# Hybrid decoder layer: the last 25 sample sums move from VectorE to TensorE, and half of the sample heads are searched early

## Chip, cores, metric

One core of a Trainium2 chip runs the whole layer. The metric is the device time of one execution in microseconds. The kernel works in float32 throughout.

## The reference, cut to what matters

The layer takes 256 prompt tokens and 64 sample tokens (8 sequences of 8). After an S5 branch and an attention branch (before the part concerned here), both are merged, projected, normalised, and sent through a PEER expert mixer, with a second norm:

```python
merged = sigmoid(gate_s) * (ssm_out @ w_branch_ssm) + sigmoid(gate_a) * (attn_out @ w_branch_attn)
h = _layer_norm(ALPHA * x + merged @ w_out, ln1_g, ln1_b)
# _peer, for each token, 8 heads:
q = h @ w_q                                  # 8 heads x 2 halves x 128
s1, s2 = q[..., 0, :] @ k1.T, q[..., 1, :] @ k2.T        # 128 sub keys each
v1, i1 = top_k(s1, 16); v2, i2 = top_k(s2, 16)
top, pos = top_k(v1[:, None] + v2[None, :], 16)          # of 256 pairs
eidx = 128 * i1 + i2 of the 16 best pairs; gate = softmax(top)
act = gelu(h . peer_u[eidx])                 # 16384 x 2048 table, one row per token, head, place
f = sum over 128 (head, place) of gate * act * peer_v[eidx]
y = _layer_norm(ALPHA * h + f, ln2_g, ln2_b)
```

For the 64 sample tokens, the half of the heads with its own partition of the 128 is handled side by side: partition t holds heads 0 to 3 of token t, partition 64 + t heads 4 to 7. So a sample token's expert sum is 64 rows deep (`EA`, 4 pairs of heads of 16 places), and the two partitions of a token are added at the end by `pairs`, a 128x64 matrix of two identities stacked.

## The kernel before

Each engine has its own program, in order, with semaphores between them. The parts that matter here, in order of time:

**The sample tokens' products.** `sample_product` streams weights of 1 MB per chunk through four ring slots (SyncE issues a chunk when `used` shows a slot free) and multiplies each by `halves` (L807): four matmuls with a stationary tile of 64 columns, the left and right 1024 output columns going to the lower and upper 64 partitions of a bank. The last such product is the expert query (`A_Q`, 16 chunks). ScalarE then copies the queries out of PSUM, TensorE turns them (L823), ScalarE stages them, TensorE takes the sub-key scores of both groups of four (L850), ScalarE stages them (`sx_a`, semaphore `a_sx`). VectorE's `sample_topk(0)` searches the first pair of heads (L1626 to L1661) and GpSimd begins to gather rows.

**The merge** (`merge_tile`, 16 tiles, three weight chunks each): TensorE forms gates and branches, ScalarE takes the sigmoid, VectorE multiplies and adds (L1729, L1730). Tile i needs VectorE's product i - 2. Behind each product VectorE does `sample_steps(i)`: the searches of the other head pairs (i = 1, 2, 3), then the dots of table `A_DOTS` (L1692, a u row against h) and the additions of table `A_ADDS` (L1706, `acc_a += weight * v row`). GpSimd issues one indirect DMA for each row (L1322), 128 x 8 KB, in the same order; there are four buffers for u (`URING`) and four for v (`VA`).

**The output product** (16 tiles, one chunk each): VectorE adds each to the residual (L1735), followed by `sample_steps(16 + i)`. Before TensorE starts it, all 16 merge products must be there.

**The prompt tokens' norm.** TensorE forms the mean over all features by a matrix of ones (L892); VectorE subtracts it (L1746), ScalarE squares, TensorE sums the squares (L897), VectorE and ScalarE take the root, VectorE scales (L1758), ScalarE applies gain and bias (L1198), TensorE turns h into token rows (L908). The 20 additions left by the tables stand in VectorE's program at three places: 3 ahead of the centring, 3 ahead of the variance, 14 behind the scaling:

```python
REST = [V_TO[-1], V_TO[-1] + 3, V_TO[-1] + 6, EA]
...
for e in range(REST[2], EA):
    sample_add(e)
```

**The prompt tokens' queries** (16 tiles, L532 again) and their sub-key scores (L918); VectorE searches the heads one by one (`tile_topk`), starting with head 0 as soon as its two columns of scores are staged (L1216) and VectorE has come to it. From then on GpSimd gathers the prompt tokens' u rows (L1366), VectorE takes dots (L1768), and after two heads v rows are gathered too and TensorE sums them with diagonal matrices (L958, `diag`, built by L1782). The sample tokens' sum is finished by two `halves`, of `adiag` with h and of `pairs` with `acc_a`, once the queries are done. Two prompt tiles of 8 heads of 16 places make 256 u rows and 256 v rows. The DMA queue of GpSimd carries the gathers, the one of SyncE the weights; both use the same 16 DMA engines.

## Time and profile before

| | before |
|---|---|
| median of 3 runs | 2716.46 us |
| lowest, highest | 2712.96, 2722.33 us |
| profiled execution, its time | 2715.4 us |
| its span, first to last instruction | 2713.6 us |
| mean granted TensorE clock | 0.943 |
| TensorE matmul busy | 2216.9 us (82%) |
| TensorE weight load busy | 1307.4 us (48%) |
| VectorE busy | 1526.3 us (56%) |
| GpSimd busy | 945.5 us (35%) |
| ScalarE busy | 198.6 us (7%) |
| DMA | 959.31 MB, mean 354 GB/s |
| chain that ended last | DMA 44%, PE 26%, DVE 12%, issue 12%, POOL 6% |

In the rows PE is TensorE's matmuls, PEld its weight loads, DVE VectorE, ACT ScalarE, POOL GpSimd, SPq the DMA issues of SyncE. L12 is line 12 of the kernel.
### The profile page before, as it was taken

The page shows a single profiled execution, that of the slowest core. Times are in us where ns is not written, and L with a number is a line of the kernel's source. Part 1 is how long each engine was busy: PE and PEld are TensorE (multiplying, and loading weights), DVE is VectorE, ACT ScalarE, POOL GpSimd, SP SyncE. Part 2 cuts the span into 40 slices and gives each one's busy share as a digit, 9 for nine tenths or more (in the row PEclk, how much of TensorE's full clock was granted, in tenths as well). Part 3 has the DMA queues.
Part 4 walks back from the last instruction along what each step waited for, and adds up shares of the span by engine and source line. Part 5 has one row for each costly group of instructions (what it writes and reads, how often), then busy time and mean ns, then how long its engine had stood idle before and what let it go on. Part 6 is the DMA issues. An engine that isn't in the chain of part 4 may idle for free.

```text
span 2713.6 us, 26266 instructions
## 1 busy us (share of the span) xinstructions
PE 2216.9 (82%) x9018; PEld 1307.4 (48%) x9018; DVE 1526.3 (56%) x2405; ACT 198.6 (7%) x375; POOL 945.5 (35%) x892
## 2 busy tenths in 40 slices
PE   8999999977779999797893777777777877777888
PEld 6666577741228888685782223333322333322333
DVE  7799820200015756767768565566666666666544
ACT  0111120300000100000201000000000000000000
POOL 0111111110002333432336445555544655544542
PEclk9999999989999999898896899999999999999999
DMA  5222376879997999999788999999999999999997
GB/s 206 101 103 101 111 295 259 320 276 420 378 380 307 393 422 422 421 422 401 310 350 317 422 421 422 422 421 422 422 422 422 418 421 416 422 422 422 422 385 304
DMA packets 138501, 959.31 MB, mean 354 GB/s; under 512 B 16448, under 2 KB 19264, under 8 KB 27840
## 3 DMA queue, kind: packets, MB, share of 16 engines
q0 software_dynamic: 101376, 725.66, 65.0%
q1 hardware_dynamic: 37056, 232.72, 21.6%
q8 instruction: 44, 0.72, 0.1%
q14 instruction: 25, 0.20, 0.0%
HBM read 950.42 MB, written 6.85 MB: 353 GB/s over the span
## 4 chain that ended last, share of the span: by engine, by line
DMA 44%; PE 26%; DVE 12%; issue 12%; POOL 6%; SPq 0%; ACT 0%; POOLq 0%; DVEq 0%; ACTq 0%
DMA arena<-in_peer_u,arena 27%; DMA arena<-in_peer_v,arena 9%; PE ps L560 7%; PE ps L958 7%; PE ps L532 6%; DMA arena<-in_w 5%; POOL arena L1366 4%; PE ps L807 2%; DMA arena<-in_cache 2%; DVE arena L1768 1%; DVE arena L1692 1%; POOL arena L1322 1%; PE ps L699 1%; DVE arena L1706 1%; PE ps L580 1%
## 5 line engine op out<-in xcount | busy, mean ns | idle before, releaser
L958 PE MATMUL ps<-arena 128*128 128x512 f32 x1984 | 919.3, 616 | 286.8 <-DVE arena L1782 279.0
L1768 DVE CUSTOM_DVE_ANT_0 arena<-arena 128x2048 f32<-128x2048 f32 x256 | 587.6, 2297 | 416.0 <-DMA arena<-in_peer_u,arena 414.2
L958 PEld LDWEIGHTS ps<-arena 128*128 128x128 f32 x1984 | 378.2, 197 | 827.9 <-issue 827.7
L532 PE MATMUL ps<-arena 128*128 128x256 f32 (+1 forms) x2944 | 676.4, 391 | 25.8 <-DVE arena L1730 21.7
L532 PEld LDWEIGHTS ps<-arena 128*128 128x128 f32 x2944 | 559.1, 191 | 133.4 <-issue 28.4
L1366 POOL DMA_INDIRECT arena<-in_peer_u,arena x256 | 323.5, 1264 | 502.6 <-DVE arena L1768 436.0
L1366 POOL DMA_INDIRECT arena<-in_peer_v,arena x256 | 296.7, 1159 | 126.5 <-issue 73.5
L1322 POOL DMA_INDIRECT arena<-in_peer_u,arena x64 | 95.0, 1484 | 415.4 <-DVE arena L1661 248.2
L560 PE MATMUL ps<-arena 128*128 128x320 f32 x768 | 216.3, 437 | 0.0
L807 PE MATMUL ps<-arena 128*64 128x512 f32 (+1 forms) x624 | 155.0, 626 | 50.4 <-DMA arena<-in_w 48.0
L1706 DVE SCALAR_TENSOR_TENSOR arena<-arena 128x2048 f32<-128x2048 f32 x63 | 148.1, 2351 | 76.0 <-DMA arena<-in_peer_v,arena 73.8
L1692 DVE CUSTOM_DVE_ANT_0 arena<-arena 128x2048 f32<-128x2048 f32 x64 | 145.8, 2290 | 63.9 <-DMA arena<-in_peer_u,arena 63.8
L560 PEld LDWEIGHTS ps<-arena 128*128 128x128 f32 x768 | 142.7, 190 | 69.4 <-issue 14.8
L1322 POOL DMA_INDIRECT arena<-in_peer_v,arena x64 | 93.6, 1463 | 155.8 <-DVE arena L1706 137.4
L807 PEld LDWEIGHTS ps<-arena 128*64 128x64 f32 (+1 forms) x624 | 40.6, 141 | 162.6 <-DMA arena<-in_w 102.9
L1228 ACT ACT_TABLE_LOAD x16 | 20.5, 1283 | 1113.9 <-DVE arena L1768 1113.9
L1297 POOL DMA_DIRECT2D arena<-in_cache x64 | 34.1, 534 | 151.4 <-PE ps L699 146.7
L1267 POOL COPY arena<-arena 128x18 f32 x32 | 7.1, 222 | 222.3 <-DVE arena L1481 222.3
L547 PE MATMUL ps<-arena 128*128 128x320 f32 x256 | 71.1, 442 | 7.3 <-DMA arena<-in_w 7.3
L1355 POOL COPY arena<-arena 128x8 int32 (+1 forms) x64 | 61.8, 965 | 30.9 <-DVE arena L1661 23.5
L1782 DVE TENSOR_SCALAR arena<-arena 128x128 f32<-128x128 f32 x256 | 72.1, 281 | 0.3
L699 PE MATMUL ps<-arena 128*32 128x128 f32 x1664 | 56.9, 291 | 15.1 <-DMA arena<-in_cache 15.1
(251 smaller groups left out, 1214.8 us busy)
## 6 DMA issues: line engine op xcount, KB each, us to landing
arena<-in_w SPq DMA_DIRECT2D x204, 1024.0 KB, 7.8
arena<-in_cache POOLq DMA_DIRECT2D x48, 768.0 KB, 8.6
arena<-in_cache POOLq DMA_DIRECT2D x16, 1024.0 KB, 6.6
arena<-in_peer_u,arena POOLq DMA_INDIRECT x320, 16.2
arena<-in_peer_v,arena POOLq DMA_INDIRECT x320, 17.4
out_kv<-arena SPq DMA_DIRECT2D x4, 960.0 KB, 11.3
arena<-in_xT SPq DMA_DIRECT2D x4, 640.0 KB, 7.7
arena<-in_ln SPq DMA_DIRECT2D x2, 1024.0 KB, 15.1
```

The costliest lines, as they stand in the source:

```text
L532: ins = pe.matmul(out, lhs(k), rhs(k), start=(k == 0), stop=(k == n - 1))
L547: ins = pe.matmul(ps[:, n % 2, 0:T], slot(n % RING)[:, t, :], xT[:, t, :], start=(t == 0), stop=(t == KT - 1))
L560: ins = pe.matmul(ps[:, n % 2, 0:T], s[:, t, :], xT[:, t, :], start=(t == 0), stop=(t == KT - 1))
L699: ins = pe.matmul(ps[32 * lane:32 * lane + 32, 6, at:at + P], window(lane, b, g, c), tile_[:, lane, blk - c0, :], start=(lo == 0 and n == ...
L807: ins = pe.matmul(ps[c * SAMPLE:(c + 1) * SAMPLE, bank + b, :], lhs, chunk[:, c * HALF + b * 512:c * HALF + (b + 1) * 512], start=first, s ...
L958: ins = pe.matmul(ps[:, b0 + q, :], diag[:, e % DIAGS, :], vb[v][:, q * 512:(q + 1) * 512], start=False, stop=True, skip_group_check=True)
L1322: pool.indirect_dma_start(buf, None, A[table], off).then_inc(sem_, 16)
L1366: pool.indirect_dma_start(bufs_[s], None, A[table], off).then_inc(sems[s], 16)
L1692: dve.tensor_tensor_reduce(ub[k], ub[k], htok_a, 1.0, 0.0, ALU.mult, ALU.add, act_a[:, e:e + 1]).then_inc(ua_used, 1)
L1706: STT(acc_a, vb[k], wgt_a[:, e:e + 1], acc_a, ALU.mult, ALU.add).then_inc(va_used, 1)
L1768: dve.tensor_tensor_reduce(ub[k], ub[k], htok[a], 1.0, 0.0, ALU.mult, ALU.add, act_[:, place, e:e + 1]).then_inc(u_used, 1)
L1782: TS(diag[:, e % DIAGS, :], ident, wgt[:, e:e + 1], None, ALU.mult).then_inc(dg_ready, 1)
```

## The change

It has two halves.

*Early search.* The query weights of the sample tokens are laid out anew, so that chunks 0 to 7 hold the output columns of bank 0 for all 16 row blocks (two row blocks per chunk) and chunks 8 to 15 those of bank 1. TensorE turns and scores the first half between chunks 8 and 10. VectorE searches pair 0 then, takes six dots (`A_PRE`), searches pair 1, and only then enters the merge; pairs 2 and 3 follow at steps 0 and 1. The tables `A_DOTS` and `A_ADDS` are new: after merge step 14, 49 dots and 29 additions are done instead of 46 and 25, and after the output product 39 additions instead of 44.

*Sums on TensorE.* The last 25 rows of v (39 to 63) are not added by VectorE. VectorE scales `pairs` by the row's weights, one 128x64 tile for each row, into the four buffers of `diag`. TensorE multiplies it with the gathered row by `halves` into banks 6 and 7 of PSUM: 4 rows behind the mean, 4 behind the variance, 17 behind the transposes and ahead of the queries. The v buffer is released by TensorE. The final two `halves` add to the same banks, the transposes use banks 0 to 3.

```diff
-A_DOTS = [3, 4, 4, 5, 5] + [3, 2] * 5 + [3] + [1] * 15 + [0]
-A_ADDS = [0] * 5 + [2, 3] * 5 + [2] + [1] * 15 + [2]
-U_TO = [sum(A_DOTS[:i + 1]) for i in range(SLOTS_B)]
+A_PRE = 6
+QPARTS = KT // 2
+A_DOTS = [4, 4, 4, 3, 3] + [3, 2] * 5 + [3] + [1] * 12 + [0] * 4
+A_ADDS = [0, 0, 0, 2, 2] + [2, 3] * 5 + [2] + [0, 1] * 8 + []
+U_TO = [A_PRE + sum(A_DOTS[:i + 1]) for i in range(SLOTS_B)]
...
-REST = [V_TO[-1], V_TO[-1] + 3, V_TO[-1] + 6, EA]
+N_ADDS = V_TO[-1]
+REST = [N_ADDS, N_ADDS + 4, N_ADDS + 8, EA]
...
-            sample_product(A_Q, KT, 6, lambda t: hT_a[:, t, :])
-            pe.wait_ge(a_q, 1)
-            sample_turned(2, q_a)
+            def query_chunk(t):
+                n = N_GLU + A_Q + t
+                b, k = t // QPARTS, n % RING
+                pe.wait_ge(wsem[k], 16 * (n // RING + 1))
+                for kk in range(2):
+                    row = 2 * (t % QPARTS) + kk
+                    for c in range(2):
+                        at = (2 * kk + c) * 512
+                        ins = pe.matmul(ps[c * SAMPLE:(c + 1) * SAMPLE, 6 + b, :], hT_a[:, row, :],
+                                        ring[:, k, at:at + 512], start=(row == 0), stop=True, skip_group_check=True)
+                ins.then_inc(used, 1)
...
+            for t in range(KT):
+                query_chunk(t)
+                if t == QPARTS:
+                    query_turned(0)
+                if t == QPARTS + 1:
+                    query_scores(0)
+            query_turned(1)
+            query_scores(1)
             pe.wait_ge(a_sx, 2)
...
+            def pair_sums(c):
+                for e in range(REST[c], REST[c + 1]):
+                    k = e % VA
+                    pe.wait_ge(a_pairs, e - N_ADDS + 1)
+                    pe.wait_ge(vsem[k], 16 * (e // VA + 1))
+                    halves(6, diag[:, e % DIAGS, 0:SAMPLE], vb[k], e == N_ADDS).then_inc(va_used, 1)
+            pe.wait_ge(va_used, N_ADDS)
+            pair_sums(0)
...
             ins.then_inc(var_done, 1)
+            pair_sums(1)
...
-                        ins = pe.transpose(ps[:, 4 + n % 4, t * P:(t + 1) * P],
+                        ins = pe.transpose(ps[:, n % 4, t * P:(t + 1) * P],
                                            xT[:, 4 * q + t, a * P:(a + 1) * P], ident)
                     ins.then_inc(ht_done, 1)
+            pair_sums(2)
+            pe.wait_ge(ht_ready, 4 * PT)
...
-            pe.wait_ge(a_summed, 1)
-            halves(4, adiag[0:SAMPLE, 0:SAMPLE], htok_a[0:SAMPLE, :], True)
-            halves(4, pairs, acc_a, False).then_inc(a_f, 1)
+            halves(6, adiag[0:SAMPLE, 0:SAMPLE], htok_a[0:SAMPLE, :], False)
+            halves(6, pairs, acc_a, False).then_inc(a_f, 1)
...
             def sample_v(e):
+                if e == 0:
+                    pool.wait_ge(a_sx, 2)
                 if e >= VA:
                     pool.wait_ge(va_used, e - VA + 1)
...
-            pool.wait_ge(a_sx, 2)
+            for e in range(A_PRE):
+                sample_u(e)
...
             sample_topk(0)
+            for e in range(A_PRE):
+                sample_dot(e)
+            sample_topk(1)
             for i in range(KT):
...
             def rest_of_sum(c):
                 for e in range(REST[c], REST[c + 1]):
-                    sample_add(e)
+                    if e % PTOP == 0:
+                        head_weights(e // PTOP)
+                    if e >= N_ADDS + DIAGS:
+                        dve.wait_ge(va_used, e - DIAGS + 1)
+                    TS(diag[:, e % DIAGS, 0:SAMPLE], pairs, wgt_a[:, e:e + 1], None, ALU.mult).then_inc(a_pairs, 1)
...
-            for e in range(REST[2], EA):
-                sample_add(e)
-            dve.wait_ge(va_used, EA)
-            dve.sem_inc(a_summed, 1)
+            rest_of_sum(2)
```

How the order moves is seen best at two places. TensorE, from the mean to the start of the query loop, before and then with the change (here a matmul is one row entry, and L810 is `halves` in the changed file):

```order
L892 MATMUL ps<-arena 128x256 x16
L897 MATMUL ps<-arena 128x256 x16
L908 MATMUL ps<-arena 128x128 x32
L922 UNCONDITIONAL_BRANCH
L922 ISA
```

```order
L922 MATMUL ps<-arena 128x256 x16
L810 MATMUL ps<-arena 64x512 x16
L938 MATMUL ps<-arena 128x256 x16
L810 MATMUL ps<-arena 64x512 x16
L950 MATMUL ps<-arena 128x128 x32
L810 MATMUL ps<-arena 64x512 x68
L967 UNCONDITIONAL_BRANCH
```

Between the mean, the variance, the transposes and the queries there are now 4, 4 and 17 rows' sums of four matmuls each.

VectorE, from the last residuals (L1735, in the changed file L1788) to the first copy of the first prompt search (L1626, L1672), before and then with the change (L1706 is an addition, L1797 a scaled `pairs`):

```order
L1735 SCALAR_TENSOR_TENSOR arena<-arena,ps 128x256
L1706 SCALAR_TENSOR_TENSOR arena<-arena 128x2048 x5
L1746 TENSOR_TENSOR arena<-arena,ps 128x4x256 x4
L1706 SCALAR_TENSOR_TENSOR arena<-arena 128x2048
L1701 TENSOR_TENSOR arena<-arena 128x16
L1706 SCALAR_TENSOR_TENSOR arena<-arena 128x2048 x2
L1749 TENSOR_SCALAR arena<-ps 128x256
...
L1758 TENSOR_TENSOR arena<-arena 128x4x256 x4
L1706 SCALAR_TENSOR_TENSOR arena<-arena 128x2048 x14
L1626 COPY arena<-arena 128x256
```

```order
L1788 SCALAR_TENSOR_TENSOR arena<-arena,ps 128x256 x2
L1756 SCALAR_TENSOR_TENSOR arena<-arena 128x2048
L1797 TENSOR_SCALAR arena<-arena 128x64 x4
L1803 TENSOR_TENSOR arena<-arena,ps 128x4x256 x4
L1797 TENSOR_SCALAR arena<-arena 128x64 x4
L1806 TENSOR_SCALAR arena<-ps 128x256
...
L1815 TENSOR_TENSOR arena<-arena 128x4x256 x4
L1797 TENSOR_SCALAR arena<-arena 128x64
L1745 TENSOR_TENSOR arena<-arena 128x16
L1797 TENSOR_SCALAR arena<-arena 128x64 x16
L1672 COPY arena<-arena 128x256
```

22 additions of a whole row (2 of them still of the table) become one addition and 25 scalings of a small tile; the wait for a gathered row has gone from VectorE's program to TensorE's.

## Rows read from the trace of the kernel before

**Rows 1.** Page, part 2: span in 40 equal slices, rate of the DMA engines.
```profile
GB/s 206 101 103 101 111 295 259 320 276 420 378 380 307 393 422 422 421 422 401 310 350 317 422 421 422 422 421 422 422 422 422 418 421 416 422 422 422 422 385 304
```

**Rows 2.** Windows: stretch, length, busy (x instructions) of PE, PEld, DVE, ACT, POOL, clock, DMA, GB/s.
```profile
784.00:812.00 28.00, 22.52 (x96) 5.61 (x92) 0.00 (x0) 0.00 (x0) 0.00 (x0) 1.00 1.01 425
812.00:950.00 138.00, 135.56 (x638) 119.05 (x637) 90.12 (x200) 14.37 (x19) 42.03 (x29) 1.00 0.89 351
950.00:1144.00 194.00, 173.38 (x798) 150.69 (x796) 122.27 (x94) 9.44 (x13) 68.97 (x49) 0.97 1.01 422
1145.00:1257.00 112.00, 111.95 (x512) 98.37 (x513) 76.32 (x62) 0.22 (x1) 40.23 (x31) 0.99 1.01 422
1300.00:1307.00 7.00, 3.11 (x14) 2.72 (x15) 6.93 (x7) 5.24 (x11) 0.00 (x0) 0.50 0.47 194
```

**Rows 3.** Timeline: the last two merge products, the first output tile.
```profile
1126.87 0.42 DVE L1730 TENSOR_TENSOR arena<-arena 128x256 f32<-128x256 f32 x1
...
1144.30 0.43 DVE L1730 TENSOR_TENSOR arena<-arena 128x256 f32<-128x256 f32 x1
...
1145.05 112.20 PE L532 MATMUL ps<-arena 128*128 128x256 f32 x512 [18.33 <-DVE arena L1730]
```

**Rows 4.** Timeline: end of the output product, last residual, TensorE's mean.
```profile
1257.09 5.34 PE L892 MATMUL ps<-arena 128*128 128x256 f32 x24
...
1271.31 0.41 DVE L1735 SCALAR_TENSOR_TENSOR arena<-arena,ps 128x256 f32<-128x256 f32 x1
```

**Rows 5.** Timeline: first prompt head's scores out, its search begins.
```profile
1336.50 0.38 ACT L1216 ACTIVATE arena<-ps 128x256 f32 x1 [6.69 <-PE ps L918]
1352.58 0.29 DVE L1626 COPY arena<-arena 128x256 f32<-128x256 f32 x1
```

**Rows 6.** Timeline: TensorE's last chunk of the sample query product.
```profile
810.39 1.94 PE L807 MATMUL ps<-arena 128*64 128x512 f32 x8 [0.55 <-DMA arena<-in_w]
```

**Rows 7.** Timeline, 812 to 832: start, length, engine, line, operation, idle before it and releaser.
```profile
816.75 0.29 DVE L1626 COPY arena<-arena 128x256 f32<-128x256 f32 x1 [45.11 <-ACT arena L1167]
817.89 142.28 PE L532 MATMUL ps<-arena 128*128 128x256 f32 x658 [0.98 <-ACT arena L1167]
827.52 1.00 POOL L1322 DMA_INDIRECT arena<-in_peer_u,arena  x1 [248.20 <-DVE arena L1661]
```

**Rows 8.** Timeline: from the variance to the first query matmul.
```profile
1296.10 0.42 DVE L1749 TENSOR_SCALAR arena<-ps 128x256 f32<-128x256 f32 x1
1301.76 7.98 ACT L1198 ACTIVATE arena<-arena 128x256 f32<-128x256 f32 x16 [3.00 <-DVE arena L1758]
1303.89 3.94 PE L908 MATMUL ps<-arena 128*128 128x128 f32 x16 [7.83 <-ACT arena L1198]
1313.80 14.69 PE L532 MATMUL ps<-arena 128*128 128x256 f32 x64
```

**Rows 9.** Timeline: first prompt gather's issue, the dot that waits for it.
```profile
1363.72 0.96 POOL L1366 DMA_INDIRECT arena<-in_peer_u,arena  x1 [0.83 <-POOL arena L1355]
1369.14 2.29 DVE L1768 CUSTOM_DVE_ANT_0 arena<-arena 128x2048 f32<-128x2048 f32 x1 [6.70 <-DMA arena<-in_peer_u,arena]
```

**Rows 10.** Page, part 5: groups by line, x count, busy us, mean ns.
```profile
L1706 DVE SCALAR_TENSOR_TENSOR arena<-arena 128x2048 f32<-128x2048 f32 x63 | 148.1, 2351 | 76.0 <-DMA arena<-in_peer_v,arena 73.8
L1782 DVE TENSOR_SCALAR arena<-arena 128x128 f32<-128x128 f32 x256 | 72.1, 281 | 0.3
```

**Rows 11.** Timeline: the last query weight tile's issue, VectorE's next batch of dots.
```profile
1404.82 0.33 SPq L430 DMA_DIRECT2D arena<-in_w  x1
1408.41 2.29 DVE L1768 CUSTOM_DVE_ANT_0 arena<-arena 128x2048 f32<-128x2048 f32 x1
```

**Rows 12.** Timeline: gather issues on GpSimd, while VectorE adds and while it is idle.
```profile
1305.05 9.71 DVE L1706 SCALAR_TENSOR_TENSOR arena<-arena 128x2048 f32<-128x2048 f32 x4
1307.66 3.00 POOL L1322 DMA_INDIRECT arena<-in_peer_v,arena  x1 [9.63 <-DVE arena L1706]
1338.23 0.94 POOL L1322 DMA_INDIRECT arena<-in_peer_v,arena  x1 [3.10 <-DVE arena L1706]
```

More of the change, by code:

```diff
@@ L842, in _, with query_turned, query_scores @@
             pe.wait_ge(a_tr, 4)
-            sample_product(A_Q, KT, 6, lambda t: hT_a[:, t, :])
-            pe.wait_ge(a_q, 1)
-            sample_turned(2, q_a)
-            pe.wait_ge(peer_in, 2 * 16)
-            for b in range(2):
+            def query_chunk(t):
[9 more added lines that the diff above has]
+                ins.then_inc(used, 1)
+            def query_turned(b):
+                pe.wait_ge(a_q, b + 1)
+                for t in range(4):
+                    ins = pe.transpose(ps[:, 2 + b, t * P:(t + 1) * P], q_a[:, (4 * b + t) * P:(4 * b + t + 1) * P], ident)
+                ins.then_inc(a_t, 1)
+            def query_scores(b):
+                pe.wait_ge(peer_in, 2 * 16)
                 pe.wait_ge(a_tr, 5 + b)
@@ L1164, in _ @@
                                ACT.Copy).then_inc(a_tr, 1)
-            for b in range(2):
                 act.wait_ge(a_sxd, b + 1)
@@ L1908, in lay_out @@
     lo = WS + 3 * NHEAD * HD
-    rows = (x["w_in"][:, lo:lo + D], x["w_in"][:, lo + D:], x["w_branch_ssm"], x["w_branch_attn"], x["w_out"],
-            x["peer_w_q"])
+    w_q = x["peer_w_q"].reshape(QPARTS, 2, P, 2, 2, 512).transpose(4, 0, 2, 1, 3, 5)
+    rows = (x["w_in"][:, lo:lo + D], x["w_in"][:, lo + D:], x["w_branch_ssm"], x["w_branch_attn"], x["w_out"], w_q)
     parts = (np.stack(order), glu, *rows, np.stack([gs, ga, branch], axis=1), tiles_of(x["w_out"], KT, P),
```

32 lines of the change are left out of this document (17 added, 15 removed).

## The prediction

> **What bounds the kernel now.** I first read the page's forty slices [rows 1]: from slice 15 on the DMA rate stands near 422 GB/s, with one gap in slices 19 to 22 (401, 310, 350, 317). One row of an expert table is 8 KB per partition, 1.05 MB per gather, so at 422 GB/s a gather takes 2.485 us of all DMA engines. Next I read the windows [rows 2]. They show in turn: the sample tokens' query weights at the DMA limit (425 GB/s), the first 138 us of the merge with spare DMA (351), and the rest of the merge and the output product at the limit (422 each). After about 1500 us the slices show 422 again nearly to the end: there the kernel is 512 gathers at the DMA rate, and nothing in the change touches those. So **the time moves by as much as the first search of the prompt tokens moves**, corrected for what lies between it and the steady part. All times below are on the profiled execution's clock.
>
> Three waits matter before that search. (1) The last merge product comes out of VectorE at 1144.30, 17.4 us after the one before it, and TensorE had been waiting 18.33 us for it [rows 3]. VectorE was late because it waited for gathered rows while DMA ran at its limit. (2) TensorE finishes the 16 output tiles and starts the mean at 1257.09, but the last residual comes at 1271.31 [rows 4], since VectorE is again behind with gathers. (3) The scores of the first prompt head are ready at 1336.9, and VectorE begins to search them only at 1352.58 [rows 5], because the 20 sample additions left over come first. The new order bears on (2) and (3).
>
> **The first half of the change: early search.** The query product now makes its eight column groups in two halves. It has the same weights, bytes and matmuls, so its 28 us at 425 GB/s stay. The first half's transposes and scores fit into TensorE's gaps there (a chunk is 1.94 us of every 2.49, [rows 6]). The scores of two heads come about 17 us earlier, and the first gather, issued at 827.52 now [rows 7], should go at about 810.5. The merge starts some 2 us earlier than 817.89, but that is hidden, since TensorE waits for VectorE at the merge's end anyway. On GpSimd's queue the wait for the second scores moves from the first u row to the first v row, where it is long over: nothing.
>
> What does 17 us of earlier gathers buy? From 812 to 950 the DMA engines left (422 - 351) GB/s x 138 us = 9.8 MB unused, 9.3 gathers or 23.2 us of them [rows 2]. Against this the new table asks for more before the last merge product: 49 dots and 29 additions instead of 46 and 25, which is 7 more gathers, 17.4 us. And not all of the unused time can be filled: four u buffers cover 10 us, and two searches of some 10 us each ([rows 7], copy to first gather) now stand almost back to back ahead of the merge's first steps. Following the dots one by one with 2.3 us each and DMA shared equally with the weight stream, I find about 5 us of idle DMA in the second of them and 2.7 us in the third, 7.7 in all. The output product then starts 17.4 - 23.2 + 7.7 = **+1.9 us later**. Bounds: -5.8 if no DMA time is lost, +7 if 13 us are. I take the value between, because the trace before loses time at each such search too.
>
> The output product itself stays 112 us: now at 422 GB/s [rows 2], afterwards with 36 transfers (16 weight tiles, 20 rows) instead of 48, some 90 us of DMA. TensorE ran through it without a gap, so what is taken out of it saves nothing there; it is only postponed. What they do buy is VectorE on time: the last residual should follow the last tile at once. Wait (2) goes.
>
> **The second half: 25 sums on TensorE.** Counted from E, the end of the last output tile (1257.09 now): the mean's 32 matmul passes take 7.1 (5.34 for 24, [rows 4]). The four pair sums behind it take 1.94 each, the price of a chunk of the same shape [rows 6]: E+14.9. The fourth's row is fetched after the last addition and lands by E+9, so it is covered. The variance takes 7.1 with the clock kept up: E+22.0. From the variance to the first normalised tile 5.7, to the first transpose 2.1, and to the first query matmul 9.9 [rows 8]; the next four pair sums fit into the first two of these: E+39.7. So far this is 17 us earlier than now.
>
> Then come **17 pair sums ahead of the queries on TensorE's queue**, and only four rows can wait in buffers. Row 51 is not asked for before row 47 is used, E+41.6; it lands 5.4 us after its issue, as the first row into idle DMA does [rows 9], at E+47.3. Twelve more at 2.485 (ring of four, a turn of 1.9 + 0.3 + 5.4 us is under four transfers) end at E+77.1, and with the last sum the queries begin at E+79.1. The first head's scores need 23.1 us more (1313.80 to 1336.9, [rows 5, 8]): E+102.2. Now the search begins at 1352.58, E+95.5. That is **+6.7 us**, bounds +3 (sums somewhat under 1.94 us where they run together, and landings a little quicker) and +10 (some issues stretched, below). VectorE's side, a 128x64 scaling, is under the 0.28 us of a 128x128 one [rows 10], hidden under the gathers. The two half-megabyte loads on SP's queue fall behind the transposes and are done before row 51. The removed additions, 20 x 2.35 us on VectorE [rows 10], stood ahead of wait (3); they are gone, but what is late next is TensorE.
>
> Last, the queries' weights. They run until 1404.82 now, before VectorE starts the second batch of dots at 1408.41 [rows 11]. Afterwards the queries start some 24 us later and the search only 8.6, so two more weight tiles, 5.0 us of DMA, fall among those dots, which wait for DMA after almost each. I take **+4.0**, bounds 0 and +5.
>
> Sum: 1.9 + 6.7 + 4.0 = +12.6 us on the 2715.4 us of the profiled execution, **2728**. The median of the runs is 2716.5, one microsecond above it, which I leave in the rounding. Bounds: 2713 to 2737.
>
> **Two rules weighed.** A row lands 5.4 us after its issue into idle DMA [rows 9]. The Trainium skill, DMA: Bandwidth & Descriptors, section "Anatomy of one DMA — SWDGE (gpsimd) path", fits about 2.0 us plus the bytes at 436 GB/s, an estimate of 4.4 us here; by it the sum would be 1.0 us smaller. A gather's issue on GpSimd took 3.00 us while VectorE ran additions and 0.94 when VectorE was idle [rows 12]; I book no gain, since 2.485 us of transfer cover either in a steady train. The Trainium skill, SBUF — State Buffer, section "Who interferes with whom", speaks against this change: a scaling by a scalar may hold the port that GpSimd writes descriptors with, for its whole length, while additions of two SBUF tensors take only the read side; by it the removed additions were harmless and the new scalings would add an estimated 13 x 0.2 = 2.6 us to the train. The rows on the additions do not fit it.
>
> **Rivals.** *A, no change to be measured*: the holes in the early merge fill up (-5.8), and the weights' contention is absorbed: -5.8 + 6.7 + 0 = +1, 2716. For it: four more rows can be in flight early. Against it: the back-to-back searches. 16%.
> *B, faster*: what held VectorE in the merge is not the DMA rate but the turn-round of four buffers. Then earlier dots let the merge run at TensorE's pace, wait (1) goes too (-18), and the sum is -18 + 6.7 + 4.0 = -7, up to -12 with the contention absorbed: about 2706. It decides if the 131 transfers due between 812 and the last product (78 gathers, 52 weight tiles, one in flight) need not take 2.485 us each. Against it: 422 GB/s and a full DMA share over 194 us [rows 2]. 14%.
> *C, slower still*: TensorE's clock. In the transposes TensorE idles much, and the granted clock was 0.50 there, the 1.2 GHz level [rows 2]; pair sums with DMA waits between them might stay at it. A sum then takes twice as long, over 3.4 us, more than its transfer: 17 x 1.0 us above the train, and after it slow queries; about +28 with the rest, 2743. Against it: the sample query chunks have the same shape and gaps, and the granted clock there was 1.00 [rows 2, 6]. The Trainium skill, TensorE: Matmul & The Clock Gate, section "HAM oscillation — how this bites in real kernels", shows matmul bursts with DMA waits between them falling back to half rate. 8%.
>
> **Numbers.** A measurement of this kernel tells about 0.3% (8 us) from no change. The main case has 62%: with +5 to +22 it lies mostly beyond 8 us, so 48 points are slower and 14 no change. With A's 16 the same is 30%, with C's 8 slower is 56%, B gives 14% faster. The range 2713 to 2743 leaves out B and little above.
>
> **What would show it.** In the profile after: first sample gather near 810; last merge product at 1143 to 1150; the last residual within a microsecond of the last tile; an idle TensorE between pair sums, waiting for in_peer_v, for some 30 us after the transposes; first query matmul near 1338 instead of 1313.8; the first prompt search within 2 us of its scores, near 1361. The prediction is wrong if the last merge product comes near 1127, or if the pair sums after the transposes end before 1325.

## The result and the profile after

| | before | changed |
|---|---|---|
| median (runs) | 2715.71 us (6) | 2734.83 us (6) |
| lowest, highest | 2712.88, 2722.33 us | 2728.45, 2741.18 us |
| profiled execution, its span | 2715.4, 2713.6 us | 2741.18, 2739.4 us |
| TensorE matmul, VectorE, GpSimd busy | 2216.9, 1526.3, 945.5 us | 2265.7, 1473.6, 924.6 us |
| first prompt search begins | 1352.58 | 1369.92 |

The ratio of changed to before is 1.0063, 95% interval 1.0044 to 1.0082: **19 us slower** by the medians, where +12 was forecast. The profiled execution of the changed kernel is the slowest of its six, so a second one was taken later; that run is among the experiments.

VectorE does 53 us less, as its additions are gone, and the kernel is slower: its busy time was not what bound it. The slices of the page show where DMA time went (rate in 40 slices, 68.5 us each; before in [rows 1]):
```profile
GB/s 204 100 102 100 118 309 258 319 290 416 380 378 349 406 422 422 421 422 275 254 339 308 417 421 414 421 420 421 422 422 422 418 422 422 422 422 422 421 384 303
```
Slice 13 has risen (307 to 349), and slices 19 to 22 have fallen from 401, 310, 350, 317 to 275, 254, 339, 308. The windows show the same by stage (columns as in [rows 2]): the early merge is fuller, its second part is 8 us longer at the same 422 GB/s, the output product has spare DMA, and so has the train of rows behind it:
```profile
812.00:950.00 138.00, 132.29 (x615) 114.57 (x612) 91.50 (x170) 12.86 (x17) 45.13 (x33) 1.00 0.92 378
950.00:1152.00 202.00, 177.76 (x813) 153.28 (x811) 129.07 (x99) 9.66 (x14) 69.49 (x50) 0.96 1.01 422
1153.00:1266.00 113.00, 112.84 (x514) 99.08 (x515) 60.13 (x56) 0.22 (x1) 33.17 (x22) 0.98 0.93 376
1305.00:1347.00 42.00, 32.72 (x136) 9.60 (x134) 3.30 (x13) 0.43 (x1) 12.17 (x13) 0.97 0.82 329
```
VectorE's timeline has the last two merge products (L1783, against [rows 3]) and the last residual (L1788, against [rows 4]). The last product is 8.1 us later than before, the residual only 0.2 us behind the end of the last tile at 1265.65:
```profile
1134.03 0.43 DVE L1783 TENSOR_TENSOR arena<-arena 128x256 f32<-128x256 f32 x1
...
1152.41 0.42 DVE L1783 TENSOR_TENSOR arena<-arena 128x256 f32<-128x256 f32 x1
...
1265.85 0.42 DVE L1788 SCALAR_TENSOR_TENSOR arena<-arena,ps 128x256 f32<-128x256 f32 x1 [6.49 <-PE ps L535]
```
TensorE's timeline from there on: 16 output tiles, mean (L922), 4 sums (L810), variance (L938), 4 sums, transposes (L950), 17 sums, queries (L535):
```profile
1153.16 112.66 PE L535 MATMUL ps<-arena 128*128 128x256 f32 x512 [19.28 <-DVE arena L1783]
1265.65 7.07 PE L922 MATMUL ps<-arena 128*128 128x256 f32 x32
1272.65 7.09 PE L810 MATMUL ps<-arena 128*64 128x512 f32 x32
1279.67 7.17 PE L938 MATMUL ps<-arena 128*128 128x256 f32 x32
1286.77 7.09 PE L810 MATMUL ps<-arena 128*64 128x512 f32 x32
...
1304.72 8.29 PE L810 MATMUL ps<-arena 128*64 128x512 f32 x32
1313.87 1.94 PE L810 MATMUL ps<-arena 128*64 128x512 f32 x8 [0.85 <-DMA arena<-in_peer_v,arena]
1317.75 1.94 PE L810 MATMUL ps<-arena 128*64 128x512 f32 x8 [1.94 <-DMA arena<-in_peer_v,arena]
1320.21 1.94 PE L810 MATMUL ps<-arena 128*64 128x512 f32 x8 [0.53 <-DMA arena<-in_peer_v,arena]
...
1345.54 1.94 PE L810 MATMUL ps<-arena 128*64 128x512 f32 x8 [0.52 <-DMA arena<-in_peer_v,arena]
1347.41 14.08 PE L535 MATMUL ps<-arena 128*128 128x256 f32 x64
```
The starts between 1317.75 and 1345.54 are 2.45 to 2.50 us apart, but for one row that comes 0.7 us late (steps of 3.16 and 2.31): a sum takes 1.94 us and TensorE then idles 0.5 us until the next row lands. That is a train at DMA's rate, in front of the queries. Behind it stand the first search and the end of VectorE's wait for the scores (against [rows 5]):
```profile
1369.50 0.38 ACT L1259 ACTIVATE arena<-ps 128x256 f32 x1 [6.70 <-PE ps L963]
...
1369.92 0.30 DVE L1672 COPY arena<-arena 128x256 f32<-128x256 f32 x1 [32.56 <-ACT arena L1259]
```
VectorE, which went straight from additions into the search before, now stands idle 32.56 us ahead of it.

### The profile page after: what moved, and what is told of

Its sections match the earlier page's. It is cut to its first block, busy times and chain, and to the rows that moved or that the text cites. A ratio compares the mean times of both kernels' runs of the same rounds, so it can differ in the third digit from the quotient of the medians.

```text
span 2739.4 us, 26667 instructions
## 1 busy us (share of the span) xinstructions
PE 2265.7 (83%) x9218; PEld 1318.7 (48%) x9218; DVE 1473.6 (54%) x2405; ACT 198.9 (7%) x376; POOL 924.6 (34%) x892
## 4 chain that ended last, share of the span: by engine, by line
DMA 39%; PE 29%; issue 12%; DVE 12%; POOL 6%; ACT 1%; SPq 0%; POOLq 0%; DVEq 0%; ACTq 0%
DMA arena<-in_peer_u,arena 27%; PE ps L535 9%; PE ps L563 7%; PE ps L1002 6%; DMA arena<-in_peer_v,arena 4%; DMA arena<-in_w 4%; POOL arena L1412 4%; DMA arena<-in_cache 2%; PE ps L810 2%; DVE arena L1822 2%; POOL arena L1365 1%; DVE arena L1738 1%; PE ps L702 1%; PE ps L583 1%; POOL arena L1401 1%
## 5 line engine op out<-in xcount | busy, mean ns | idle before, releaser
L535 PE MATMUL ps<-arena 128*128 128x256 f32 (+1 forms) x2944 | 677.2, 391 | 31.3 <-DVE arena L1783 28.7
L535 PEld LDWEIGHTS ps<-arena 128*128 128x128 f32 x2944 | 557.7, 191 | 141.6 <-issue 27.9
L1412 POOL DMA_INDIRECT arena<-in_peer_v,arena x256 | 298.7, 1167 | 132.3 <-issue 81.2
L810 PE MATMUL ps<-arena 128*64 128x512 f32 (+1 forms) x696 | 171.3, 624 | 52.6 <-DMA arena<-in_w 41.6
L1365 POOL DMA_INDIRECT arena<-in_peer_v,arena x64 | 77.3, 1208 | 167.6 <-DVE arena L1756 111.0
L810 PEld LDWEIGHTS ps<-arena 128*64 128x64 f32 (+1 forms) x696 | 46.7, 141 | 173.9 <-DMA arena<-in_w 86.7
L1756 DVE SCALAR_TENSOR_TENSOR arena<-arena 128x2048 f32<-128x2048 f32 x38 | 89.3, 2350 | 41.5 <-DMA arena<-in_peer_v,arena 39.0
## 6 DMA issues: line engine op xcount, KB each, us to landing
out_kv<-arena SPq DMA_DIRECT2D x4, 960.0 KB, 11.3
```

The costliest lines, as they stand in the source:

```text
L535: ins = pe.matmul(out, lhs(k), rhs(k), start=(k == 0), stop=(k == n - 1))
L810: ins = pe.matmul(ps[c * SAMPLE:(c + 1) * SAMPLE, bank + b, :], lhs, chunk[:, c * HALF + b * 512:c * HALF + (b + 1) * 512], start=first, s ...
L1365: pool.indirect_dma_start(buf, None, A[table], off).then_inc(sem_, 16)
L1412: pool.indirect_dma_start(bufs_[s], None, A[table], off).then_inc(sems[s], 16)
L1756: STT(acc_a, vb[k], wgt_a[:, e:e + 1], acc_a, ALU.mult, ALU.add).then_inc(va_used, 1)
```

## The experiments

Four milestones serve for all of them: E, the end of the last output tile; S, the start of the first prompt search; the third prompt search; and the span's end, always 1259 to 1264 us behind that third search. Each kernel was timed beside the kernel before, whose median was 2716.9 to 2717.3 us in these comparisons. E, S and the third search are read from one profiled execution of each kernel, so small differences between them also hold the chance of that execution.

| kernel | median, us | ratio to before, 95% | E | S | third search |
|---|---|---|---|---|---|
| before | 2715.7 | | 1257.1 | 1352.6 | 1451.5 |
| changed | 2734.8 | 1.0044 to 1.0082 | 1265.7 | 1369.9 | 1475.8 |
| changed, again | 2738.3 | 1.0064 to 1.0095 | 1265.7 | 1368.1 | 1468.1 |
| sums alone | 2731.2 | 1.0031 to 1.0057 | 1257.4 | 1365.8 | 1466.8 |
| search alone | 2723.9 | 1.0008 to 1.0027 | 1262.9 | 1360.7 | 1464.3 |
| searches spread | 2727.4 | 1.0025 to 1.0051 | 1257.7 | 1360.6 | 1463.2 |
| old counts | 2716.5 | 0.9991 to 1.0012 | 1248.4 | 1355.6 | 1456.5 |
| sums between queries | 2715.8 | 0.9984 to 1.0002 | 1262.5 | 1346.6 | 1450.7 |
| sums behind first scores | 2710.1 | 0.9970 to 0.9987 | 1260.6 | 1337.3 | 1445.8 |
| old counts, between | 2708.8 | 0.9957 to 0.9978 | 1242.0 | 1338.3 | 1445.8 |
| forty additions | 2694.0 | 0.9904 to 0.9938 | 1243.5 | 1326.5 | 1432.4 |
| forty additions, spread | 2693.5 | 0.9896 to 0.9926 | 1242.1 | 1328.8 | 1435.9 |
| before, thin weights | 2702.7 | 0.9938 to 0.9963 | 1258.6 | 1350.4 | 1447.9 |
| changed, thin weights | 2725.3 | 1.0020 to 1.0039 | 1260.6 | 1366.9 | 1459.0 |

**One half alone: the sums.**
```diff
--- before, with pair_sums, head_weights and rest_of_sum of the change
-REST = [V_TO[-1], V_TO[-1] + 3, V_TO[-1] + 6, EA]
+REST = [N_ADDS, N_ADDS + 4, N_ADDS + 8, EA]     # N_ADDS = 44: 4, 4 and 12 sums
```

> The kernel before, with the last 20 sample sums on TensorE (4 behind the mean, 4 behind the variance, 12 behind the transposes) and nothing of the early search. My theory, that the change's cost is made of more gathers before the last merge product, of a train of 17 instead of 12 rows before the queries, and of query weights that fall among the first dots: last merge product at 1144 as before, last residual still near 1271, queries start near 1333 (12 rows: 4 from buffers, one at 5.7 us, seven at 2.49), first prompt search near 1356 (3 us later than before), weights among the dots another 5: 2723 us, 2715 to 2729, some 12 below the changed kernel. Rival, that TensorE's sums cost by themselves (each a serial turn of wait, sum and next issue) and the early search nothing: 2733 or more, like the changed kernel.

Measured: 2731.2 us, 8 above my number, outside my range (to 2729) and nearer to the rival's. The merge is as before, and the train is 12 rows long; but the queries start at 1343.32 and not at 1333. TensorE's timeline shows why (L893 mean, L808 sums, L909 variance):
```profile
1257.42 5.34 PE L893 MATMUL ps<-arena 128*128 128x256 f32 x24
1270.86 3.78 PE L893 MATMUL ps<-arena 128*128 128x256 f32 x8 [8.10 <-DVE arena L1752]
1275.79 1.94 PE L808 MATMUL ps<-arena 128*64 128x512 f32 x8 [1.15 <-DVE arena L1761]
...
1285.52 3.48 PE L808 MATMUL ps<-arena 128*64 128x512 f32 x8 [2.31 <-DMA arena<-in_peer_v,arena]
1288.93 7.17 PE L909 MATMUL ps<-arena 128*128 128x256 f32 x32
```
The late last residual (wait (2) of the prediction) is still there, 8.1 us, and the four sums behind the mean wait another 5.1 us, 2.7 of them for rows and 2.4 for VectorE (L1761). The fourth of them takes 3.48 us instead of 1.94, because the granted clock has fallen to 0.55 there, near the 1.2 GHz level. This is rival C's mechanism, for one sum (columns as in [rows 2]):
```profile
1285.50:1289.00 3.50, 3.48 (x9) 0.91 (x9) 0.00 (x0) 0.00 (x0) 0.00 (x0) 0.55 0.98 410
```
Before, the late residual was hidden: the first scores were ready 15.7 us before VectorE came to them [rows 5], more than the 9.35 us that TensorE had waited. With the sums on TensorE the path to the first search runs over TensorE, and every wait in front of it counts. So the sums cost 14 us by themselves, by where they stand and by what they wait for, and not, as the rival has it, by a serial turn: in the train the steps are 2.48 us, DMA's rate.

**The other half alone: the search.**
```diff
--- changed
-REST = [N_ADDS, N_ADDS + 4, N_ADDS + 8, EA]
+REST = [N_ADDS, N_ADDS + 3, N_ADDS + 6, EA]     # 25 sample_add on VectorE, no pair_sums
```

> The changed kernel with its last 25 additions back on VectorE (3, 3 and 19), the early search kept. My theory: last merge product near 1152 as in the changed kernel, last tile near 1266 with the last residual right behind it; VectorE then needs for 25 additions what it needed for 20 (81 us from the last residual to the first prompt search) plus 5 x 2.49, so the first search comes near 1360, 10 us before the changed kernel's and 7 after the kernel before's, and the query weights are in by then: about 2724 us, 2718 to 2732. Rival, that the sums on TensorE are the half that helps: the search no earlier than 1370 and 2735 us or more.

Measured: 2723.9 us, first search at 1360.65, both as my theory had them. The halves cost 14.2 and 6.9 us, 21 together, and the whole change 19 to 21. That they add up is in part chance: the sums alone pay for the late residual with a train of 12 rows, the whole change has no late residual and a train of 17, and at the first search the halves are 13.2 and 8.1 us late where the whole change is 17.3 and 15.5.

**Idle DMA in the merge.**
```diff
--- changed
-            sample_topk(1)                          # ahead of the merge
...
-                if i < PAIRED - 2:
-                    sample_topk(i + 2)
+                if 1 <= i < PAIRED:
+                    sample_topk(i)
...
-A_ADDS = [0, 0, 0, 2, 2] + [2, 3] * 5 + [2] + [0, 1] * 8 + []
+A_ADDS = [0] * 5 + [3, 3] * 4 + [2, 3] + [2] + [0, 1] * 8 + []
```

> The changed kernel with the second to fourth search of the sample heads put back behind merge steps 1 to 3 (and additions from step 5 on), so that no two searches stand back to back; the counts before the last merge product are the same 49 dots and 31 additions in the table. My theory, that searches back to back empty the four u buffers and leave DMA idle (14.4 us of transfers between 812 and 950, where I had forecast 7.7): the idle time falls to 5 to 9 us, last merge product near 1145, 2727 to 2731 us, 4 to 8 below the changed kernel. Rival, that the idle time belongs to the number of searches and not to their places: last merge product at 1150 to 1153 and 2732 or more.

Measured: 2727.4 us, in my range. The window of 812 to 950 has 399 GB/s instead of 378:
```profile
812.00:950.00 138.00, 137.02 (x638) 120.59 (x639) 96.91 (x177) 10.38 (x14) 41.74 (x33) 1.00 0.99 399
```
That is 138 x (422 - 399) / 422 = 7.5 us of idle DMA against 14.4. So the idle time hangs on where the searches stand. The last merge product moved from 1152.4 to 1143.4, but 3.1 us of that lie ahead of the merge: this execution came to it earlier. The table has all kernels, with the working of the prediction: start of the output product = 1145.05 + 17.4 for the seven gathers more (none in the kernels with the merge of before or the old counts) - 23.2 + idle DMA. Its last two columns count instead from the start of the last sample query chunk (810.39 before, [rows 6]).

| kernel | GB/s, 812 to 950 | idle, us | start by the sum | start seen | last query chunk | from it to the start |
|---|---|---|---|---|---|---|
| before | 351 | 23.2 | | 1145.1 | 810.4 | 334.7 |
| sums alone | 352 | 22.9 | 1144.8 | 1145.0 | 810.9 | 334.0 |
| before, thin weights | 351 | 23.2 | 1145.1 | 1145.8 | 812.4 | 333.4 |
| changed | 378 | 14.4 | 1153.7 | 1153.2 | 811.0 | 342.2 |
| changed, again | 382 | 13.1 | 1152.4 | 1152.2 | 810.8 | 341.4 |
| changed, thin weights | 381 | 13.4 | 1152.7 | 1147.9 | 806.1 | 341.7 |
| sums between queries | 383 | 12.8 | 1152.1 | 1150.4 | 809.6 | 340.8 |
| sums behind first scores | 386 | 11.8 | 1151.1 | 1147.2 | 807.7 | 339.5 |
| search alone | 388 | 11.1 | 1150.4 | 1149.9 | 810.6 | 339.3 |
| searches spread | 399 | 7.5 | 1146.8 | 1144.2 | 807.8 | 336.4 |
| old counts | 379 | 14.1 | 1136.0 | 1135.0 | 812.0 | 323.0 |
| old counts, between | 382 | 13.1 | 1135.0 | 1129.8 | 808.4 | 321.4 |
| forty additions | 383 | 12.8 | 1134.7 | 1130.9 | 809.9 | 321.0 |
| forty additions, spread | 388 | 11.1 | 1133.0 | 1129.0 | 811.0 | 318.0 |

The sum misses by up to 5.2 us, and part of that is not of the merge: the executions come to it between 806.1 and 812.4. Counted from the last query chunk, the same merge takes the same time within 3 us: 333.4 to 334.7 in three executions with the merge of before, 339.3 to 342.2 in six with the changed one, 321.0 to 323.0 in three with the old counts. By the means, seven gathers more cost 19.1 us (17.4 at DMA's rate), the early search at equal counts gives 12.2, and spreading the searches gives 4.5 in the changed kernel.

**Fewer transfers before the last product.**
```diff
--- changed
-A_DOTS = [4, 4, 4, 3, 3] + [3, 2] * 5 + [3] + [1] * 12 + [0] * 4
-A_ADDS = [0, 0, 0, 2, 2] + [2, 3] * 5 + [2] + [0, 1] * 8 + []
+A_DOTS = [3] * 5 + [3, 2] * 5 + [3] + [1] * 15 + [0]
+A_ADDS = [0] * 5 + [2, 3] * 5 + [2] + [1] * 15 + [2]
```

> The changed kernel with the early search kept but with as many dots and additions behind each step of the merge as in the kernel before (44 additions on VectorE, 20 sums on TensorE, 12 of them behind the transposes). My theory, that the number of transfers before the last merge product sets when it comes: 7 gathers less are 17 us less, last merge product at 1135 to 1140 instead of 1152, output tiles end near 1250, first search near 1344 (12 rows instead of 17), and 2705 to 2716 us. Rival, that DMA time which the back-to-back searches leave idle is not made good, or that VectorE is then late with the additions in the output product: last merge product above 1145 and 2720 or more.

Measured: 2716.5 us, just above my range. The last merge product comes at 1134.21, a little before my 1135 to 1140, the output product starts at 1134.97, and E is 1248.35, 17.3 us before the changed kernel's. That this is so near to seven gathers at 2.485 us (17.4) is chance; by the table it is 19.1. But S came at 1355.6 and not at 1344, because with 48 transfers in the output product the last residual is late again, and the four sums behind the mean then wait another 4.4 us:
```profile
1248.35 5.34 PE L922 MATMUL ps<-arena 128*128 128x256 f32 x24
1262.66 3.78 PE L922 MATMUL ps<-arena 128*128 128x256 f32 x8 [8.97 <-DVE arena L1788]
```
So it was not the early search that took wait (2) away in the changed kernel, but the 12 rows fewer in the output product, seven of them moved ahead of it and five behind it.

**The train out of the queries' way.** Here the change's queue order on TensorE is put to the test.
```diff
--- changed, TensorE's queue; each scaled matrix has a buffer of its own
-            pair_sums(2)
+            pair_rows(REST[2], REST[2] + 4)
...
                    if k:
                        subkey_scores(i, k - 1)
+                    lo = REST[2] + 4 + 4 * (i * RING + k)
+                    pair_rows(min(lo, EA), min(lo + 4, EA))
```

> The changed kernel with its last 17 sums no longer in one piece ahead of the queries, but 4 ahead of them and up to 4 behind each query tile (each scaled matrix has its own buffer; GpSimd waits for the last sums only where it takes the buffers over). My theory, that TensorE's queue order puts a train of rows at DMA's rate and then the queries' 22 us one behind the other on the path: the two now overlap, the first prompt search comes near 1354 instead of 1370, and the time falls by 10 to 18 us against the changed kernel, to 2717 to 2725. Rival, that DMA is the limit there in any case and the rows and the query weights just share it: the search above 1365 and 2731 or more.

Measured: 2715.8 us, 19 below the changed kernel and a little better than my range. S moved from 1369.9 to 1346.6; 3.1 us of that stand ahead of E, and from E to S it is 84.1 us instead of 104.3. In TensorE's timeline (L819 sums, L544 queries, L975 scores) no sum waits for a row any more; the rows come in while TensorE works on a query tile:
```profile
1301.61 8.12 PE L819 MATMUL ps<-arena 128*64 128x512 f32 x32
1309.66 7.17 PE L544 MATMUL ps<-arena 128*128 128x256 f32 x32
1316.76 7.09 PE L819 MATMUL ps<-arena 128*64 128x512 f32 x32
1323.78 7.17 PE L544 MATMUL ps<-arena 128*128 128x256 f32 x32
1330.79 0.61 PE L975 MATMUL ps<-arena 128*128 128x128 f32 x4
```
The next kernel takes the four leading sums away too.
```diff
--- sums between queries
-            pair_rows(REST[2], REST[2] + 4)
+Q_SUMS = [4, 4, 9]      # sums behind query tile 0, 1, 2
```

> As the kernel with the sums between the query tiles, but with none ahead of the first query tile: 4 behind each of the first two tiles, the last 9 behind the third, when the first head's scores are out. My theory, that each sum ahead of those scores costs TensorE's 1.77 us: four fewer, so the first prompt search comes 7 us earlier, near 1339.5, and the time is 2709 to 2713 us. Rival, that the first u row of the prompt is bound by GpSimd's queue, where the last sample rows stand ahead of it and wait for sums that now come later: its issue stays near 1357 and the time at 2715 or more.

Measured: 2710.1 us, S at 1337.26. From E to S it is 76.7 us, 7.4 less than with the four leading sums, as my theory has it. The first prompt row is issued at 1348.88, 11.6 us behind S, against 11.1 to 11.3 in the kernel before, the changed one and the last one: GpSimd's queue, the rival, did not hold it.

**Both together, then the residual.**
```diff
--- old counts, and Q_SUMS = [4, 4, 4]
+                    pair_rows(lo, lo + Q_SUMS[i * RING + k])
```

> The kernel with the old counts, its 12 late sums now behind the first three query tiles, four each. My theory: the fewer gathers before the last merge product (17 us) and the overlap of rows and queries (14 us at the first search) come from different places and add up: output tiles end near 1248, the last residual still 9 us late, first prompt search near 1341, 2701 to 2708 us. Rival, that the queries' weights and the dots then want DMA at once, so the dots lose what the search gains: 2712 or more.

Measured: 2708.8 us, S at 1338.25, 3 us earlier than expected; the time is just above my range. The two gains do not add up: E is 18.6 us earlier than in the kernel with the sums behind the first scores, but the time only 1.4 us less. TensorE waits 10.2 us for the last residual, and S is no earlier.
```diff
--- the same with
-A_ADDS = [0] * 5 + [2, 3] * 5 + [2] + [1] * 15 + [2]
+A_ADDS = [0] * 5 + [2, 3] * 5 + [2] + [1] * 13 + [0] * 3      # Q_SUMS = [4, 4, 8]
```

> The same with 40 instead of 44 additions on VectorE: the four taken out stood in the output product, whose 48 transfers at 2.485 us are 119 us against TensorE's 112. 16 sums stand behind the first three query tiles (4, 4, 8). My theory: with 44 transfers the rows no longer hold VectorE back, the last residual comes with the last tile (1248), the idle 9 us of TensorE go, first prompt search near 1326 to 1332, 2692 to 2700 us. Rival, that the four rows more behind it take back what is won (2.485 us each, on GpSimd's queue ahead of the prompt's rows): 2703 or more.

Measured: 2694.0 us, ratio 0.9921 (0.9904 to 0.9938): **23 us faster than before and 41 faster than the changed kernel**, with the same two ideas, other counts and the sums behind the query tiles. S is 1326.46, in my range, though the last residual does not quite come with the last tile. The waits of TensorE from 1100 to 1340 name what is left; the wait for the residual (L933) is 3.5 us instead of 10.2, and the wait for the last merge product (L546) 10.3 instead of the changed kernel's 19.3:
```profile
PE ps L546 <- DVE arena L1798: 10.3, 1, 10.3
PE ps L933 <- DVE arena L1803: 3.5, 1, 3.5
PE ps L964 <- ACT arena L1264: 3.4, 1, 3.4
PE ps L821 <- DMA arena<-in_peer_v,arena: 3.0, 1, 3.0
```
No kernel joined the early search and these counts with the last additions left on VectorE, so what the sums on TensorE are worth in this kernel is not measured. The spread searches were then added to it, by the edit shown above.

> The kernel with 40 additions and the sums between the query tiles, and the sample heads' searches put back behind merge steps 1 to 3. My theory, that the gain from the spread searches (7 us, shown on the changed kernel) comes from the merge and adds to the rest: last merge product near 1126 instead of 1132, 2685 to 2689 us. Rival, that at these smaller counts the merge is held by TensorE's pace or by the four u buffers rather than by the DMA time lost early: unchanged, 2692 to 2696.

Measured: 2693.5 us, no gain. The rival has the number, but not the reason: the merge does get faster, 318.0 us from the last query chunk instead of 321.0 to 323.0, and TensorE's wait for the last merge product falls from 10.3 to 7.6. But the wait for the last residual grows from 3.5 to 5.2 (mean interrupted until 1252.59 against 1252.30). What was won at one place was waited for at the next.

**The changed kernel again.** The same code.

> The changed kernel itself once more, for a second profiled execution: its first was the slowest of its six (2741.2), and the last merge product came at 1152.4 there, but at 1149.9 and 1150.4 in two kernels that are the same up to that point. My theory, that some 3 us of the difference between forecast and profile are chance of that execution in the merge: median 2731 to 2736, last merge product at 1149 to 1151, third search 103 to 106 us behind the first. Rival, that the lateness belongs to the kernel: last product at 1152 or later and 2736 or more.

Measured: 2738.3 us, the last merge product at 1151.44 and the output product starting at 1152.19. The median is the rival's, and so is the merge: counted from the last query chunk, it takes 341.4 us here and 342.2 in the first execution, and 339.3 to 341.7 in the four other executions with the same merge. Only how early an execution comes to the merge is chance. What differed most between the two profiled executions, 10.2 us in span, lay behind the first search: 100.1 us from the first to the third instead of 105.8.

**Weights among the first dots.**
```diff
--- before, and changed: the prompt queries' last 12 weight tiles
-            stream(N_OUT + RING, N_ALL)
+            stream(N_OUT + RING, N_ALL, WSLOT // 8)     # columns loaded of each tile
```

> The kernel before, with only the first eighth of each of the prompt queries' last 12 weight tiles loaded (the rest of those tiles keeps what was in the buffer, so the later heads' queries are other numbers; instruction counts stay). Both theories: 12 x 7/8 x 2.485 = 26 us less DMA between 1322 and 1408, of which only what falls among the first dots is on the path: faster by 5 to 12 us. It is the base for the same edit on the changed kernel.

> The same cut of the prompt queries' last 12 weight tiles on the changed kernel. My theory, that two more tiles fall among the first dots because the queries start 24 to 34 us later and the search only 9 to 17 (forecast +4.0 us, bounds 0 and +5; the stretch from first to third search was 100 to 106 us against 98.9): this kernel gains 3 to 6 us more by the cut than the kernel before does. Rival, that the weights cost both kernels the same and the longer stretch has another cause (the moments at which GpSimd builds its lists between the gathers): both gain the same within 1.5 us, and the stretch stays 2 us or more longer than in the cut kernel before.

Measured: before with thin weights 2702.7 us, ratio 0.9951 (0.9938 to 0.9963); changed with thin weights 2725.3 us, ratio 1.0029 (1.0020 to 1.0039). The cut is worth 0.49% to the kernel before, 14 us, where I had expected 5 to 12, and 0.34 to 0.50% to the changed one (from 1.0063 and 1.0079). So the medians do not show that the changed kernel gains 3 to 6 us more by it. By the four intervals the difference of the two gains is estimated at -2 us, give or take 5, so 3 us are not excluded either.

The profiled executions say something else. The two more tiles are there: between the first and the third search the queue of the weights moves 8.39 MB in the kernel before and 10.49 MB in both executions of the changed one. From the first to the second search the cut takes 5.7 us in the kernel before (46.1 to 40.4) and 5.6 to 8.0 in the changed one (44.7 and 47.1 to 39.1). From the first to the third it takes 1.3 us in the kernel before (98.9 to 97.6, in the slowest of its six runs) and 8 to 14 in the changed one (100.1 and 105.8 to 92.1). One execution of each can't decide between this and the medians. What makes the stretch from second to third search 52.9 us in one execution and 58.7 in another stays open.

## Why the prediction was right, and where it was not

The direction and the range were right: 12.6 us more were forecast, and 19 came. The median of 2734.8 lies near the upper one of the bounds 2713 and 2737, the second one, 2738.3, just beyond it and still within the range to 2743. The reason, that the time moves with the first prompt search, held roughly: at full weights the span ended 1361 to 1371 us behind the first search in every kernel, and 1259 to 1264 us behind the third. By terms, against the kernel before, in the two profiled executions of the change:

| term | forecast | measured |
|---|---|---|
| output product starts later | +1.9 | +8.1, +7.1 |
| output product itself | 0 | +0.5, +1.5 |
| end of last tile to first search | +6.7 | +8.8, +6.8 |
| first to third search | +4.0 | +6.9, +1.2 |
| third search to the end | 0 | +1.5, -1.0 |

**The first term was mis-sized.** The way of reckoning was sound: 17.4 us for seven gathers, less 23.2 of DMA that lay unused, plus what stays unused. The failing step is "7.7 in all": the unused rest was 14.4 and 13.1 us. I had put about 5 us into the second of the searches and 2.7 into the third. In the changed kernel the searches begin at 846.36, 857.20 and 877.26, and the windows show the holes (columns as in [rows 2]):
```profile
858.00:868.00 10.00, 10.00 (x48) 8.81 (x47) 8.40 (x34) 0.00 (x0) 0.00 (x0) 1.00 0.41 151
868.00:878.00 10.00, 9.20 (x43) 7.77 (x42) 9.81 (x13) 0.00 (x0) 6.67 (x4) 1.00 0.61 237
...
888.00:898.00 10.00, 9.49 (x45) 8.03 (x44) 9.61 (x13) 3.06 (x4) 6.90 (x4) 1.00 0.79 310
```
Against 422 GB/s the first two are 10.8 us of idle DMA, twice my 5, and the third is 2.7, as forecast. The bounds (up to +7) just missed the term. The old counts separate its parts: the early search gives 12.2 us instead of the forecast 15.5, and the seven gathers cost 19.1 instead of 17.4.

**The output product** stayed at 112.66 us although DMA fell to 376 GB/s in it, and wait (2) went, as forecast. What I did not see is how much this was worth: the kernels with 48 transfers in the output product, with the early search (old counts) or without it (sums alone), kept the wait and paid for it.

**The second term was right** (+6.7 against +8.8 and +6.8), nearly by each step: mean 7.07, sums 7.09 for four, variance behind them at E+21.1 (forecast 22.0), train begun at E+39.07 (39.7), row 51 in use 5.7 us after its issue (5.4), steps of 2.48, queries at E+81.8 and E+79.8 (79.1). In the first execution four sums took 8.29 instead of 7.09 us right behind the transposes, where the granted clock was still coming up from 0.50, the 1.2 GHz level, and one row came 0.7 us late; in the second execution the four took 7.25.

**The third term is not confirmed.** It was +6.9 and +1.2, either side of 4 and once beyond the bound of 5; that it fits on the mean is luck. The two more weight tiles came among the dots in both executions, but their price was not seen: in the second execution the stretch is hardly longer, and by the medians the thin weights gain the changed kernel no more than the kernel before.

**The signs.** The first sample gather went at 810.55 (forecast near 810), the last residual followed the last tile by 0.2 us, TensorE idled between sums waiting for rows, and the first prompt search began with its scores. The last merge product at 1152.4 (forecast 1143 to 1150) and the first query matmul at 1347.4 (forecast near 1338) came later, by the first term above all.

**The rivals.** *A, no change*, and *B, faster*, needed the merge to end no later. It ended 7 to 8 us later at 422 GB/s, and moved by 19.1 us with seven gathers: the number of transfers sets it, and not, as B has it, the turn-round of four buffers alone. *C*, the clock: 0.97 in the window of the train, and sums of 1.94 us but for the first four, right behind the transposes. The Trainium skill, TensorE: Matmul & The Clock Gate, section "HAM oscillation — how this bites in real kernels", describes a fall to half rate for bursts between DMA waits; with waits of 0.4 to 2.0 us between sums of 1.94 it did not occur in the train. It did occur once behind the mean of the kernel with the sums alone, where sums of 1.94 us had waits of 0.4 to 2.3 between them: the granted clock fell from 1.00 to 0.55, and the next sum took 3.48 us.

**The rules weighed.** A row was used 5.7 us after its issue, not the estimated 4.4 of the Trainium skill's DMA: Bandwidth & Descriptors. A scaling took 0.25 us and every issue of the train 0.94, so the estimated 2.6 us of lost port time by the Trainium skill's SBUF — State Buffer, "Who interferes with whom", did not come. An issue began 0.27 us behind the end of its sum, and it did so too in the kernel with the sums behind the first scores, where no scaling ran at that time. As before, it was beside long VectorE instructions that an issue took longer: 1.81 us while the four normalising products of 128x1024 ran (L1815, 1291.28 to 1295.9), 0.94 beside the scalings (L1797):
```profile
1293.78 1.81 POOL L1365 DMA_INDIRECT arena<-in_peer_v,arena  x1 [1.72 <-issue]
1295.89 0.94 POOL L1365 DMA_INDIRECT arena<-in_peer_v,arena  x1 [0.30 <-issue]
1308.15 0.94 POOL L1365 DMA_INDIRECT arena<-in_peer_v,arena  x1 [11.32 <-PE ps L810]
```

## What to carry to other kernels

Work that is moved to an engine with time to spare still stands somewhere in that engine's queue: a train of rows that arrive at DMA's rate, placed ahead of the work that the path needs, costs its whole length, and placed between its pieces little (19 us less here, by the order and a buffer for each scaled matrix). Where DMA is the limit, count the transfers due before each milestone at their rate: seven more before a milestone were 19 us (17.4 by the rate), whatever engine was idle. Moving work away from an engine that is late pays only with the wait that its lateness causes; look for that wait first, and move no more transfers than it needs (four took it from 10.2 to 3.5 us here; other numbers were not tried). And compare a stage between executions from a mark just ahead of it: here they came to the merge up to 6 us apart, while the merge itself repeated within 3.

## What was not expected of the hardware

The distance from the first to the third prompt search, 24 dots and their gathers with one search among them in the same code, was between 98.9 and 108.5 us over the kernels at full weights, and 5.8 us apart in two executions of one kernel. In the five kernels with sums between the queries it was 104.1 to 108.5, but the changed kernel's first execution, without them, had 105.8. Eleven dots behind the second search waited for DMA at most 1.55 us each in the kernel before, while in the changed one four waits of 1.9 to 3.4 us stood between them. That the moments at which GpSimd builds its lists set this was only supposed; no run tried it.
